# A second context's squares ahead of the tokens' squares, and a row copy ahead of a table load

**Trace summary.** The page is one execution under the profiler, slowest core; times in us unless marked ns, Lnnn a source line. Parts: engine busy times, 40 slices in busy tenths (PEclk is TensorE's granted clock), DMA queues, the critical chain, the costliest instruction groups (busy, mean ns, idle before and its releaser), DMA issues.

```text
span 1083.7 us, 20415 instructions
## 1 busy us (share of the span) xinstructions
PE 1058.7 (98%) x8020; PEld 965.3 (89%) x8020; DVE 789.4 (73%) x1374; ACT 546.0 (50%) x934; POOL 111.9 (10%) x133
## 2 busy tenths in 40 slices
PE   6999999999999999999999999999999999999998
PEld 1789778999999989888999999988876799999998
DVE  2688785688878777956677765698539877777776
ACT  4642485543444475656344444445337764544543
POOL 2101004000000027610000000300231010000000
PEclk9999999999999999999999999999999999999999
DMA  9981375688989816455877876377461054646451
GB/s 359 411 317 48 115 226 185 249 315 341 351 324 355 314 60 228 140 223 192 306 272 266 287 271 241 113 255 253 136 126 36 2 166 149 208 157 200 167 194 40
DMA packets 68594, 232.91 MB, mean 215 GB/s; under 512 B 12144, under 2 KB 12432, under 8 KB 68144
## 3 DMA queue, kind: packets, MB, share of 16 engines
q1 hardware_dynamic: 62496, 227.27, 58.8%
q0 software_dynamic: 5888, 3.73, 1.6%
q10 hardware_dynamic: 144, 1.05, 0.3%
HBM read 230.91 MB, written 1.05 MB: 214 GB/s over the span
## 4 chain that ended last, share of the span: by engine, by line
PE 87%; DVE 5%; DMA 3%; issue 2%; ACT 1%; POOL 1%; SPq 0%; DVEq 0%; POOLq 0%; ACTq 0%
PE bank L1763 25%; PE bank L1765 25%; PE bank L1764 25%; PE bank L2293 3%; DMA w_raw<-weights 2%; DMA a_raw<-ada 2%; DVE bank L1243 1%; PE bank L1925 1%; PE bank L1819 1%; PE bank L1790 1%; PE bank L1948 1%; PE bank L1934 1%; PE bank L1845 1%; PE bank L2168 1%; DVE nmax L1250 1%
## 5 line engine op out<-in xcount | busy, mean ns | idle before, releaser
L1763 PE MATMUL bank<-h_hi,w_hi 128*128 128x256 f32 (+2 forms) x1424 | 410.2, 288 | 6.1 <-DVE h_lo L1212 3.0
L1765 PE MATMUL bank<-h_hi,w_lo 128*128 128x256 f32 (+2 forms) x1424 | 406.5, 285 | 0.0
L1764 PE MATMUL bank<-h_lo,w_hi 128*128 128x256 f32 (+2 forms) x1424 | 405.9, 285 | 0.0
L1116 DVE TENSOR_TENSOR w_lo<-w_raw,w_hi 128x1024 fp32r<-128x1024 f32 x271 | 328.1, 1234 | 66.8 <-ACT w_hi L674 65.4
L674 ACT CAST w_hi<-w_raw 128x1024 fp32r<-128x1024 f32 x271 | 275.5, 1045 | 71.1 <-PE bank L1765 59.8
L1763 PEld LDWEIGHTS bank<-h_hi,w_hi 128*128 128x128 f32 x1424 | 270.0, 190 | 15.1 <-issue 9.2
L1764 PEld LDWEIGHTS bank<-h_lo,w_hi 128*128 128x128 f32 x1424 | 270.8, 190 | 1.6 <-issue 0.2
L1765 PEld LDWEIGHTS bank<-h_hi,w_lo 128*128 128x128 f32 x1424 | 270.6, 190 | 1.4
L1763 PE MATMUL bank<-g_hi,w_hi 128*128 128x256 f32 x544 | 153.7, 283 | 0.0
L1765 PE MATMUL bank<-g_hi,w_lo 128*128 128x256 f32 x544 | 153.1, 281 | 0.0
L1764 PE MATMUL bank<-g_lo,w_hi 128*128 128x256 f32 x544 | 153.1, 281 | 0.0
(11 more groups left out here) (181 smaller groups left out, 1242.9 us busy)
## 6 DMA issues: line engine op xcount, KB each, us to landing
w_raw<-weights SPq DMA_DIRECT2D x281, 512.0 KB, 4.9
a_raw<-ada SPq DMA_DIRECT2D x140, 512.0 KB, 5.4
vals<-ada SPq DMA_DIRECT2D x4, 512.0 KB, 8.7
a_raw<-rpb POOLq DMA_DIRECT2D x9, 224.0 KB, 14.5
bias<-rpb POOLq DMA_DIRECT2D x7, 224.0 KB, 8.1
xT<-xt SPq DMA_DIRECT2D x1, 1024.0 KB, 9.6
big<-ctx SPq DMA_DIRECT2D x1, 1024.0 KB, 14.4
big<-ctx ACTq DMA_DIRECT2D x1, 1024.0 KB, 6.2
```

Source lines behind the costliest of these rows:

```text
L1116: nc.vector.tensor_tensor(w_lo[:, s, :], w_raw[:, s, :], w_hi[:, s, :].bitcast(fp), SUB)\
L1763: nc.tensor.matmul(out, a_hi, b_hi, start=start, stop=False)
L1764: nc.tensor.matmul(out, a_hi, b_lo, start=False, stop=False)
L1765: return nc.tensor.matmul(out, a_lo, b_hi, start=False, stop=stop)
```

**Old kernel.**

- median of 3 runs: 1084.41 us (1080.74 to 1087.11)
- the profiled execution: 1085.47 us, span 1083.7 us
- busy share of the span: PE 98%, PEld 89%, DVE 73%, ACT 50%, POOL 10%
- granted TensorE clock, mean: 0.993
- ctx_2: DMA issued at, time to landing: 160.14 us, 6.2 us (median of its queue's row)
- one square (L720): 0.42 us alone, three in 1.02 us
- one addition on GpSimd (L612): 0.72 to 2.34 us, median 0.74 us
- idle time of TensorE's sums (L1845) before GpSimd, all norms: 1.2 us in 2 waits
- idle time of TensorE's columns (L1801) before ScalarE's copy, all groups: 0.9 us in 1 wait
- granted clock 187 to 188, 188 to 191, 191 to 192 us: 0.85, 0.50, 0.94
- granted clock 395 to 396, 396 to 398, 398 to 400 us: 0.96, 0.50, 0.67

**Reference program.**

```python
def rms_norm(x, g):
    y = x * lax.rsqrt(jnp.mean(jnp.square(x), axis=-1, keepdims=True) + EPS)
    return y * g

x = x + g1 * mix                                         # out-projection
x = x + g2 * swiglu(modulate(rms_norm(x, norm2_g[i]), sh2, sc2), w1, w3, w2)
...
hc = modulate(rms_norm(ctx_2, l0_norm1_2), csh1, csc1)   # third block; needs only ctx_2 and its condition
```

**Modification.** In norm 5's case all eight squares are now made at once in front of the first token square, instead of two behind each of the token squares 0 to 3. GpSimd adds norm 5's tiles before norm 2's, and the table from which TensorE takes the counts to wait for is turned round with it. The order of TensorE's own work is as it was. Apart from that, ScalarE copies the rows of group 25 in front of the load of the sigmoid's table, not behind it and a split.

```diff
-SQ_ORDER = (0, 1, 2, 5, 3, 4, 6, 7)
+SQ_ORDER = (0, 1, 5, 2, 3, 4, 6, 7)
...
             for h in range(MLA_H):
                 nc.gpsimd.tensor_copy(keysT[NOPE:QK, h, :], rope_k[NOPE:QK, :]).then_inc(rope_placed, 1)
+            add_squares(5)
             add_squares(2)
-            add_squares(5)
             add_squares(3)
...
                     if j:
                         square(n, j - 1)
-                    if j in (1, 2, 3, 4) and n == 2:
-                        square(5, 2 * j - 2)
-                        square(5, 2 * j - 1)
+                    if j == 0 and n == 2:
+                        for k in range(KT):
+                            square(5, k)
...
             norm(3)
+            ada_copy(25)
             warm(ACT.Sigmoid)
...
                 split_to(W_IN1 + max(j + LEAD, 5))
-                if j == 0:
-                    ada_copy(25)
                 if j < 4:
```

**Estimate beforehand.** TensorE, busy 98% of the span, was taken to bound the kernel. Gains of 0.95 (context wait), 1.2 (row copy wait) and 0.5 us (clock) summed to 2.65 us, or 0.24%, giving 1081.8 us, range 1078 to 1086.

**Effect.** About level: a run takes 0.48% less time than it did.

| | before | after |
|---|---|---|
| median | 1085.37 us (20 runs, 1080.52 to 1087.11) | 1079.22 us (20 runs, 1076.54 to 1081.61) |
| ratio after / before | | 0.9952, 95% interval 0.994 to 0.9964 |
| profiled execution, span | 1085.47 us, 1083.7 us | 1078.0 us, 1076.2 us |
| mean granted clock of the profiled execution | 0.993 | 0.998 |

The ratio is 5.2 us (3.9 to 6.5 us) in favour of the change, twice the 2.65 us that were forecast, though the time lies in the forecast range.

The account below looks back on a forecast made before the run.

Parts of the forecast that it names:

- The context's additions on GpSimd hold TensorE for 0.96 us, and ScalarE and GpSimd have time for them earlier: Norm ahead of the first feed-forward: with the second context's squares first, the 0.96 us wait goes; gain about 0.95 us.
- The row copy holds TensorE for 1.2 us: Odd mixer: copy moved in front of the table load ends at 391.55 us, so the whole 1.2 us wait goes.
- Behind the copy the clock is 0.50 from 395.9 to 399.4; whether that goes is open, I count a third of it, 0.5 us: Odd mixer, behind the copy's gap: half clock slows about 17 products, 1.5 us; a third counted as gain, 0.5 us.
- the first place: Norm ahead of the first feed-forward, where TensorE waits for the second context's additions on GpSimd; gain about 0.95 us.
- the second place: Odd mixer, where TensorE waits for the row copy; 1.2 us for the wait plus 0.5 us for the clock.
- The clock may fall at another point over dense products: Strongest way to slower: gaps closed, the clock falls over dense products after each of the two norms, 4 us each.
- The feared loss of 3.5 us: Cost of clock falls after both norms, about 3.5 us against 2.15 gained, giving 1085.8 us.
- The rival: Control's forecast, whole program: shift or more TensorE work moves falls away; mean clock up 0.002 or more, time level or falling.

**Why the prediction was right about the direction and short by half.**

**Main cause.** The change took away two short idle stretches of TensorE (0.96 us ahead of the last sums of the second context, 0.89 us ahead of the columns made from the row copy), and the half clock that followed each of them. A kernel that keeps both waits and only fills the idle time with a product nobody uses was 3.5 us faster than the kernel before (2.3 to 4.8); the whole change was 5.2 us faster (3.9 to 6.5, 1085.37 to 1079.22 us). The two waits as such are worth 0.96 + 1.06 = 2.0 us, which leaves 3.2 for the clock. A third way gives less: over the executions of the kernel before, the span is 0.6 us shorter for each 0.001 of mean clock, and the clock's rise from 0.9912 to 0.9953 would be 2.4 us by that (an estimate, from 29 executions of the kernel before and 20 of the changed one). So the clock brought 2.4 to 3.5 us, about half of the gain or more, where the prediction counted 0.5.

**"The context's additions on GpSimd hold TensorE for 0.96 us, and ScalarE and GpSimd have time for them earlier": right.** The context landed in 5.4 us, the eight squares ran from 165.55 to 168.12 us (forecast: 166.3 to 169.1), the additions took 4.82 us and ended at 171.2 us (forecast: about 172). The idle time of TensorE before the context's last sums fell from 0.96 us to nothing. The six additions also were quicker each, 0.80 us against 1.3 to 1.46 us for those that run beside VectorE's splits. The Trainium skill, "GPSIMD Engine Reference", section 1, "Specifications", has GpSimd sharing its interfaces to SBUF with VectorE and contending with VectorE's instructions that read two SBUF inputs; the splits are such instructions (raw minus high part), and the durations agree.

**"The row copy holds TensorE for 1.2 us": right in kind, a little large.** The prediction had TensorE end its last product at 392.99 us; in the trace that product starts at 393.01 and ends at 393.29, 0.89 us ahead of the columns at 394.18. Products follow each other 0.12 us apart, so by starts 1.06 us were there to gain, and 1.06 were gained. With only the copy moved in front of the table load the kernel was 2.9 us faster (1.7 to 4.2), and in its profile the half clock behind that place was gone too.

**"Behind the copy the clock is 0.50 from 395.9 to 399.4; whether that goes is open, I count a third of it, 0.5 us": the step that failed, by its size.** In both profiles of the changed kernel that fall is gone in full, 1.59 us between the same instructions of the first two profiles. And the same fall at the first place was left out of the sum altogether, although the table of before had it, 0.50 from 188 to 191 us. It sat under twelve row products that took 3.31 us, and they stand in front of the feed-forward's first product; at the full clock they take 1.89 us. So the first place gave 2.44 us and not 0.95. The forecast of 2.65 us lacked 1.5 us there and 1.1 us at the second place, and had 0.14 us too much for the wait; put right, these terms are 2.44 + 1.06 + 1.59 = 5.1 us. Less what a new fall cost (next paragraph) they are 4.0 to 4.6 us, beside 5.2 measured (3.9 to 6.5), so the agreement of 5.1 with 5.2 is partly luck. The terms themselves vary from one execution to another: in the second profiles of the two kernels the first place gave 3.6 us. The time of 1079.2 us lay in the forecast range of 1078 to 1086 because the range was set by the scatter of three runs, 6 us, and not because the sum was right.

**"The clock may fall at another point over dense products": it did fall at another point, for less.** In both profiles of the changed kernel it fell in the odd mixer's norm, 381 to 385 us, where in the kernel before it didn't. The norm's narrow products took 1.5 us longer there, but TensorE had waited 1.16 us for VectorE's first low part behind them, and that wait took up a part: 0.47 us were lost in the first profile and 1.06 in the second. With only the squares moved the clock fell there too, and nothing was lost up to the first product. The feared loss of 3.5 us, for two falls over dense products, didn't come.

**What the control shows.** The rival was that any shift of the program, or more work for TensorE, moves the falls about and the gain is luck. The kernel before with two products more among dense work, 20 us ahead, was slower by 0.19% (0.06 to 0.32%), which is their own 1.9 us, and in its profile both falls are there. Over all executions the mean clock was 0.991 (29 runs) and 0.990 (17 runs) for the kernel before, 0.994 for each half of the change alone, 0.995 for the change (20 runs), 0.996 with the idle time filled, 0.992 for the control. The control's own small rise, 0.0015, stays unexplained.

**What stays open.** The first profiles of the two kernels are 7.5 us apart, more than the medians, since in it the falls near 472 and 692 us were absent from the changed kernel. Near 692 us the clock fell in the second profile of the changed kernel and in three of four others (with the copy alone moved, with the idle time filled, and in the control): that one comes and goes. Near 472 us it fell in both profiles of the kernel before and in none of the six others, the control with both idle stretches among them. Nothing of the change acts there, the idle time in front of it (1.69 us) is the same in all, and why it went isn't settled. It may be worth up to 1.5 us of what was measured. So an idle stretch by itself doesn't decide it. Why the fall in the odd mixer's norm came in all three profiles of kernels with the squares moved, and in none of the five others, isn't settled either. The Trainium skill, "TensorE: Matmul & The Clock Gate", section "What's actually happening", says that the monitor behind the clock runs freely and isn't reset when a kernel starts. Falls that come and go in one and the same kernel agree with that: near 692 us it fell in one of two profiles of the changed kernel. In the kernel with only the squares moved the clock fell at the first place with no idle time before it, though up to there its instructions are those of the changed kernel, where it didn't fall in two profiles.

**What to carry to other kernels.**

Look at the granted clock behind an idle stretch of TensorE before pricing it by its length alone: here 2.0 us of waiting were worth 5 us, and the half clock stood in the windows before anything was changed. Both stretches lay amid narrow products (sums, spreads, row and column products) with dense ones to follow; whether that place matters was not tested, and longer stretches elsewhere (1.16 and 1.69 us) were mostly not followed by a fall. Compare the mean clock over many executions, as one profile shows only one pattern of falls. Move the work that is waited for into time in which its engine has nothing to do (here ScalarE's 7.65 us ahead of the first updated tile); where that can't be done, one product into a free bank in each of the two idle stretches bought 3.5 us.

**What the runs showed of the hardware that was not expected.**

- In the norm ahead of the first feed-forward, 0.94 to 0.96 us of idle time amid 5 us of narrow products was followed by the 1.2 GHz level in 4 profiles of 4; with one product of 128x128 by 128x512 in that stretch the clock stayed at 2.4 GHz in the one profile taken, and with the wait gone in 2 of 3.
- Products of fp32 rows (2 rows out, 512 columns, four side by side) took 0.28 us each mostly at the half clock and 0.16 at the full one: 3.31 against 1.89 us for twelve.
- A fall cost what no wait behind it took up: in one norm with a wait for VectorE behind its narrow products falls cost 0, 0.47 and 1.06 us in three profiles; under dense products of 256 columns one cost 1.5 to 1.6 us.
- The mean clock of the two kernels, with the same instructions in another order, differs by 0.004 (0.9912 and 0.9953), and the time with it by some 2.4 to 3.2 us of 1080.
